# Top-k rounds per block of the mixer, and where the softmax and the attention projection stand in its order

### Which function is being tuned?

```python
x = x + 0.5 * swiglu(rms_norm(x, g1), w_gate1, w_up1, w_down1)
proj = rms_norm(x, g2) @ w_in     # z, xbc, dt, q, k, v, q_idx, k_idx, w_idx, g_ssm, g_att
A = mamba2_branch(z, xbc, dt, ...)          # conv, SiLU, chunked scan in 4 groups, gated norm
# B: dsa_branch, for one block of queries
rel = relu(einsum("bqjd,bsd->bqjs", q_idx, k_idx) * 64 ** -0.5)
score = where(causal, einsum("bqj,bqjs->bqs", w_idx * 8 ** -0.5, rel), -inf)
_, sel = top_k(score, 128)                  # 128 keys per query
logits = q . k[sel] * 64 ** -0.5 - slope * |t - sel|
B = softmax(logits) @ v[sel]
x = x + (sigmoid(g_ssm) * (A @ w_ssm) + sigmoid(g_att) * (B @ w_att)) @ w_out
x = x + 0.5 * swiglu(rms_norm(x, g3), w_gate2, w_up2, w_down2)
return rms_norm(x, g4)
```

### Which lines change?

Three rounds instead of two follow each block, so that the 16 rounds end in block 7 instead of block 9 (15 in blocks 2 to 6, one in block 7). The pairs' logits come in blocks 10, 12, 14 and 16 instead of 11, 13, 15 and 17, and the products with the values in blocks 14 and 18 instead of 15 and 19. The 40 own panels now lie in blocks 0 to 17 (2.2 each instead of 2), and the 8 attention panels in blocks 18 to 23 (1.3 each instead of 2 in blocks 20 to 23). Buffers that the logits, the values' products and the own panels hold are given back accordingly. No instruction is added or removed.

```diff
-LOGIT_AT, ATT_AT, TOP_ROUNDS = 11, 20, 2
+LOGIT_AT, ATT_AT, TOP_ROUNDS = 10, 18, 3
```

### What does the profiler show before the change?

The page is one execution under the profiler, slowest core; times in us unless marked ns, Lnnn a source line. Parts: engine busy times, 40 slices in busy tenths (PEclk is TensorE's granted clock), DMA queues, the critical chain, the costliest instruction groups (busy, mean ns, idle before and its releaser), DMA issues.

```text
span 839.5 us, 9565 instructions; the slowest of 8 cores (835.5 to 839.5 us)
## 1 busy us (share of the span) xinstructions
PE 780.3 (93%) x3560; PEld 625.0 (74%) x3560; DVE 503.9 (60%) x648; ACT 413.9 (49%) x545; POOL 112.1 (13%) x134
## 2 busy tenths in 40 slices
PE   3999999999999999999998987997979997879996
PEld 2788888888888888888885866786768886667875
DVE  3643333333333334334867999978676768679994
ACT  4632322332232223223525764586756776679984
POOL 3122211222222000000500020030020011000000
PEclk9899999999999999999998999998999998999999
DMA  8232333233233232323353345445434689999991
GB/s 240 92 106 96 101 100 101 81 96 92 84 94 94 93 99 86 105 91 108 98 196 107 120 150 165 162 140 164 126 103 133 202 261 272 345 324 308 344 332 67
DMA packets 35806, 127.54 MB, mean 152 GB/s; under 512 B 4192, under 2 KB 4512, under 8 KB 35760
## 3 DMA queue, kind: packets, MB, share of 16 engines
q1 hardware_dynamic: 35424, 126.80, 47.3%
q0 software_dynamic: 192, 0.11, 0.2%
q10 hardware_dynamic: 144, 0.02, 0.0%
HBM read 126.64 MB, written 0.26 MB: 151 GB/s over the span
## 4 chain that ended last, share of the span: by engine, by line
PE 69%; DVE 21%; ACT 4%; issue 3%; DMA 2%; SPq 0%; POOL 0%; ACTq 0%; DVEq 0%
PE bank L1384 17%; PE bank L1385 17%; PE bank L1386 17%; DVE wL L980 9%; PE bank L1415 5%; PE bank L1416 4%; ACT wH L707 3%; DVE yc L1015 2%; PE bank L1502 2%; DMA raw<-w 2%; DVE score L1001 1%; DVE top L1000 1%; PE bank L1412 1%; PE bank L1569 1%; PE bank L1576 1%
## 5 line engine op out<-in xcount | busy, mean ns | idle before, releaser
L980 DVE TENSOR_TENSOR wL<-raw,wH 128x1024 fp32r<-128x1024 f32 (+2 forms) x235 | 288.3, 1246 | 214.6 <-ACT wH L707 213.6
L707 ACT ACTIVATE wH<-raw 128x1024 fp32r<-128x1024 f32 (+2 forms) x235 | 236.8, 1039 | 79.6 <-PE bank L1386 63.0
L1384 PE MATMUL bank<-aH,wH 128*128 128x512 f32 (+1 forms) x568 | 230.9, 406 | 21.2 <-DVE wL L980 16.3
L1385 PE MATMUL bank<-aL,wH 128*128 128x512 f32 (+1 forms) x568 | 224.3, 395 | 0.0
L1386 PE MATMUL bank<-aH,wL 128*128 128x512 f32 (+1 forms) x568 | 224.1, 395 | 0.0
L1384 PEld LDWEIGHTS bank<-aH,wH 128*128 128x128 f32 x568 | 109.9, 193 | 51.4 <-DVE wL L980 10.7
L1385 PEld LDWEIGHTS bank<-aL,wH 128*128 128x128 f32 x568 | 109.7, 193 | 26.3 <-issue 2.4
L1386 PEld LDWEIGHTS bank<-aH,wL 128*128 128x128 f32 x568 | 109.2, 192 | 25.2
L1415 PE MATMUL bank<-wH,aS 128*128 128x512 f32 x174 | 70.0, 402 | 3.9 <-DVE wL L980 2.1
L1385 PE MATMUL bank<-hL,wH 128*128 128x512 f32 x176 | 69.8, 396 | 0.0
L1384 PE MATMUL bank<-hH,wH 128*128 128x512 f32 x176 | 69.8, 396 | 0.0
(11 more groups left out here) (259 smaller groups left out, 876.2 us busy)
## 6 DMA issues: line engine op xcount, KB each, us to landing
raw<-w SPq DMA_DIRECT2D x221, 512.0 KB, 4.6
raw<-w SPq DMA_DIRECT2D x16, 448.0 KB, 3.3
xT<-xT_in SPq DMA_DIRECT2D x4, 512.0 KB, 10.9
raw<-w SPq DMA_DIRECT2D x2, 444.0 KB, 3.2
raw<-w SPq DMA_DIRECT2D x1, 296.0 KB, 2.5
outT<-xsk SPq DMA_DIRECT2D x2, 128.0 KB, 1.8
convc<-convc POOLq DMA_DIRECT2D x1, 60.0 KB, 8.0
gains<-gains ACTq DMA_DIRECT2D x1, 16.0 KB, 6.5
```

The costliest lines, as they stand in the source:

```text
L707: A(wH[SPLIT_OF[p]][:, 0:WIDTH[p]], raw[SLOT_OF[p]][:, 0:WIDTH[p]], ACT.Copy).then_inc(hi_done, 1)
L980: V.tensor_tensor(wL[SPLIT_OF[p]][:, 0:WIDTH[p]], raw[SLOT_OF[p]][:, 0:WIDTH[p]], wH[SPLIT_OF[p]][:, 0:WIDTH[p]].bitcast(F32), ALU.subtrac ...
L1384: mm(out, h, rh(b), start=first and b == 0, stop=False)
L1385: mm(out, h, rl_(b), start=False, stop=False)
```

### What were the times without the change?

| | before |
|---|---|
| time, median of 3 runs | 846.71 us (842.44 to 850.78) |
| the profiled execution, its own time | 841.26 us |
| its span | 839.5 us |
| TensorE (PE) busy in the span | 780.3 us, 93% |
| VectorE (DVE) busy | 503.9 us, 60% |
| ScalarE (ACT) busy | 413.9 us, 49% |
| VectorE's share of the chain that ended last | 21% |

### What was predicted before the run?

VectorE was taken to set the pace in blocks 2 to 9, TensorE to limit blocks 8 and 9 once rounds leave, and blocks 18 to 23. Terms +4 +2 -4 gave +2 us, 849 us, range 841 to 857 us.

### Did it help?

Slower: a run takes 0.53% more time than it did.

The changed kernel takes 851.3 us (median of 20 runs), the kernel before in the same series 845.7 us. The ratio is 1.0053, with a 95% interval of 1.004 to 1.0067: slower by half a per cent, 3.4 to 5.7 us by the interval. The profiled execution, itself of 851.54 us, has a span of 849.7 us on its slowest core (core 6). First the lines of the page after: the head and part 1, then part 4, the chain of work that ended last.

The account below looks back on a forecast made before the run.

Parts of the forecast that it names:

- The direction: Whole kernel: 2 us slower, about 849 us; chances 0.18 faster by over 1%, 0.59 within 1%, 0.23 slower by over 1%.
- +7.3 us for five more rounds: Blocks 2 to 6: one round more each, 5 x 1.5 us, nearly all on VectorE's path.
- about 1 us absorbed by idle time in an early block: Blocks 2 to 6: perhaps 1 us of the added rounds falls into VectorE's idle time.
- The step that failed: Blocks 8 and 9: TensorE becomes the limit after about half the removed rounds, giving -3 us instead of -5.9.
- where I had written 4.5: Blocks 7 to 9: -1.5 us for block 7's one round, -3 us for blocks 8 and 9.
- Two more of them in blocks 2 to 9: Blocks 2 to 9: about two own panels move in, 2 x 1.2 us, +2 us.
- those moved into blocks 10 to 17: Blocks 10 to 17: the own panels moved there add about 2 us.
- the four fewer panels in blocks 18 to 23: Blocks 18 to 23: TensorE is full; four matmuls fewer per panel at 0.23 us give back about 4 us.
- The logits a block earlier: Logits move the same work from odd to even blocks, and freed buffers only fill earlier: counted as zero.
- The hoped-for release of block 15: Block 15: logits and values' products no longer meet scan products, ending some 5 us of stalls; part of the 840 us case.
- +4 us up to block 10: First half of the mixer: added and removed rounds plus two moved own panels come out near +4 us.

### Why was the prediction right, and where a step of it was not?

The prediction was 849 us, 2 us more than before and within 1%; measured were 851.3 us and a ratio of 1.0053, some 4.5 us more. The direction held, and the time lies in the range, but the loss was about twice the one forecast, and some terms of the sum missed in opposite directions. The distances below are counted from VectorE's eviction of block 2 (the instruction that takes the block's product out of TensorE's bank) to a later block's, or to the second norm in the feed-forward that follows the mixer.

**The main cause: rounds moved out of balanced blocks.** The change moves five top-k rounds from blocks 7, 8 and 9 into blocks 2 to 6 of the mixer. With this part alone the kernel was slower (ratio 1.0102, interval 1.0043 to 1.0161), and its trace shows the mechanism: blocks 2 to 6, where VectorE sets the pace, take 8.2 us longer, blocks 7 to 9 return 3.7 us of it, and of the 4.5 us lag at block 10, 3.4 us are left when the second norm is reached. The changed kernel as a whole is 6.7 us behind at block 10 and 2.9 us at the second norm.

**The early blocks.** I had put +7.3 us for five more rounds, with about 1 us absorbed by idle time in an early block. It was +8.2 us, and nothing was absorbed. That idle time is VectorE waiting for ScalarE's answer to VectorE's own previous instruction, so it comes after the added round instead of under it. A round is 1.51 us from its start to the next one's, a little more than I had counted, and block 2 grew by 2.1 us: two small instructions of VectorE there (line 1202) took 0.91 us instead of 0.42 on core 0, and why is not shown.

**The step that failed: who limits blocks 8 and 9.** I said that TensorE takes over there, after about half of the two rounds. The amount was near: blocks 7 to 9 returned 3.7 us where I had written 4.5. The holder was another. With the rounds gone, VectorE waits 1.83 us after each of these evictions for ScalarE, which does the convolution's tap (0.8 us) before the next high half (1.05 us); two rounds had covered that. With 12 matmuls a block (2.8 us) left out of blocks 8 to 10, beside the moved rounds, these blocks were as long as without (8.2 and 10.1 us), so TensorE was not what held them. With ScalarE's high half put ahead of its tap, the wait went in block 8, but 1.24 us of waiting for TensorE took its place, and at block 10 the lag fell by 0.6 us only. So TensorE is the next limit, close behind. That the amount came near is in part luck, as it was worked out from the wrong holder. The wait could be seen in the profile before, in blocks without rounds. VectorE there, on core 0, behind the evictions of block 0 and of block 10:

```profile
443.41 1.23 DVE L980 TENSOR_TENSOR wL<-raw,wH 128x1024 fp32r<-128x1024 f32 x1 [1.83 <-ACT wH L707]
...
548.56 1.23 DVE L980 TENSOR_TENSOR wL<-raw,wH 128x1024 fp32r<-128x1024 f32 x1 [2.56 <-ACT wH L707]
```

**The panels of the core's own rows.** Two more of them in blocks 2 to 9 were put at +2 us, those moved into blocks 10 to 17 at another +2, and the four fewer panels in blocks 18 to 23 at -4. With only the panels moved, block 10 came 2.3 us later and the stretch from block 18 to the second norm was 4.6 us shorter, so the first and the third term held. The second failed: blocks 10 to 17 took 101.7 us instead of 102.2. This part alone brought -2.8 us by the second norm and is why the whole change lost so little.

**The logits a block earlier.** Counted as zero; +0.2 us at the second norm when done alone. Inside, it was not nothing: block 10 took 17.9 us instead of 11.1, because the logits now meet the scaling of the first group's scan output, and the stretch of blocks 10 to 17 became 1.5 us longer, which the blocks behind gave back. ScalarE's exponentials stand between two loads of its function tables there. The Trainium skill, page "ScalarE: Activation LUTs", section "What ACT_TABLE_LOAD costs", puts the load at about 1283 ns and a drain beside it at about 1380 ns, some 2.66 us for every switch to another set. The trace agrees on the load, 1.28 us each in that chain, and not on the drain: the load starts 0.02 us after the activation before it ends, and the next activation 0.01 us after the load, and the measurement decides. The hoped-for release of block 15, which was my way to a faster kernel, came as a shorter block 15 (12.8 us instead of 17.4). But in the changed kernel the odd blocks from 11 to 17 were 11.2 us shorter together and the even ones from 10 to 16 13.0 us longer.

**The sum.** By stretches I had +4 us up to block 10, +2 in blocks 10 to 17 and -4 after them. Measured were +6.7, +1.8 and -5.6. The first and the last were both too small and partly cancel, and the middle one came near by luck: alone, the panels that I had charged there cost nothing, and the logits that I had counted as zero cost 1.5 us.

**What stays open.** The three parts alone sum to 3.4 - 2.8 + 0.2 = +0.8 us at the second norm, the whole change has +2.9. Up to block 10 they add up (6.8 against 6.7 us); 1.6 us of the difference arise in blocks 10 to 17. The cores lie 1 to 4 us apart at the second norm in these runs, so I can't say whether 2 us is an interaction or scatter. The 1 to 2 us more in the total time are not explained; in the profiled execution they lie behind the second norm, on cores 4 to 7.

### What carries over to other kernels?

Small filler work that is spread evenly through a software pipeline can cover a wait, which the profile then doesn't show in these blocks. Before moving it, look at a block that has no filler, at what the engine does next there and which engine's answer that needs: here the wait stood in the profile before, in block 0 and from block 10 on. Filler shorter than that wait is free, and only what exceeds it can be won back. If two limits lie close together, removing either alone shows little, so test both before calling one the cause.

### What did the runs show that I had not expected?

Of three ways to place the rounds the even one was the best, though both others moved work to blocks that seemed to have room. A round is 1.51 us and the wait for ScalarE that it can cover 1.83 us. Three rounds in blocks 2 to 6 put the kernel 4.5 us behind at block 10; one round in blocks 2 to 6 and three or four in blocks 7 to 9 put it 2.8 us behind; two in each block is the kernel before.

In the changed kernel TensorE stood still for 4.69 us ahead of block 8's product, for want of a low half. In the same place, TensorE in order of time on core 6:

```profile
522.44 0.76 PE L1384 MATMUL bank<-aH,wH 128*128 128x512 f32 x1 [4.69 <-DVE wL L980]
...
523.86 0.63 PE L1384 MATMUL bank<-aH,wH 128*128 128x512 f32 x1
524.28 0.63 PE L1385 MATMUL bank<-aL,wH 128*128 128x512 f32 x1
```

The matmuls after the pause start 0.42 us apart, those from 525.5 us on 0.23 us: the first ones ran at about half the pace. The granted clock shows it, in two stretches of 4 us with the columns of the other stretches:

```profile
522.00:526.00 4.00, 3.56 (x10) 2.89 (x11) 3.93 (x6) 0.64 (x1) 0.00 (x0) 0.57 0.43 133
526.00:530.00 4.00, 4.00 (x19) 3.25 (x18) 3.90 (x8) 2.36 (x4) 0.00 (x0) 1.00 0.70 186
```

It is 0.57 of full speed from 522 to 526 us, close to the lower of its two levels (1.2 GHz), and 1.00 (2.4 GHz) from 526 to 530 us. The waits of TensorE from 462 us to about block 8's eviction are the other face of it, first of the kernel before (core 4, to 530 us), then of the changed one (core 6, to 535 us); the columns are the waiting line, who was waited for, us in all, how often, and the longest:

```profile
PE bank L1384 <- DVE wL L980: 5.6, 2, 3.1
PE bank L1544 <- DVE xw L1243: 1.9, 1, 1.9
PE bank L1502 <- ACT tm L761: 1.6, 1, 1.6
PE bank L1415 <- DVE wL L980: 0.6, 1, 0.6
```

```profile
PE bank L1415 <- DVE wL L980: 6.9, 4, 4.9
PE bank L1384 <- DVE wL L980: 6.8, 3, 4.7
PE bank L1544 <- DVE xw L1243: 0.2, 1, 0.2
```

For a low half TensorE waited 13.7 us instead of 6.2, for all things 13.9 instead of 9.7. Rounds that VectorE does early are paid for by a starved TensorE. Whether TensorE lacks that time a few blocks later is not shown: with only the rounds moved, leaving out 2.8 us of its work in each of blocks 8 to 10 made none of them shorter.
